# Decoder layer on eight cores: key tiles of a step in one exponential, value rows scaled, first two slots and norms reordered

## The edit

Five parts. (1) Heads 3 to 7: where a step has two key tiles over the same queries, both go through one exponential over four banks with one bias. The bias difference between the tiles, a factor per head and parity of the tile, is taken out of the exponent and put on the value rows when they are evicted from PSUM, and on the ones column, which GpSimd now writes into a value buffer when its head changes; the factor is chosen so that the column's value is close to it in bf16. By the plan 456 of the 817 steps are such. (2) Evictions of values are thus multiplications with a broadcast operand, all on VectorE. (3) In a norm, variance plus epsilon moves from GpSimd to VectorE; the last copy of an own tile's norm in the prologue moves to ScalarE; norms aren't placed close to the end of a head. (4) The planner ends a head in two bookings (E0, added), waits in its order for stored keys and values to land, and books longer stores before 320 us. (5) Slot 1's own keys, values and queries are made in slot 1, halo and memory work is moved, row loads of slot 1 and the weight casts start later (80 instead of 64 us), and a cast waits for the cast three before it.

```diff
@@ plan
+def merged_step(s):
+    return s.h >= EXACT and len(s.tiles) == 2 and len({(t.lo, t.hi) for t in s.tiles}) == 1
...
+    if s == 1:
+        return out + [("q", s, 0)]
...
+def lead_late(s):
+    out = [("k", s, "oth", 0), ("k", s, "own", 0)] + [("v", s, "own", tt) for tt in range(4)]
+    for hp in range(1, 4):
+        out += [("k", s, "oth", hp), ("k", s, "own", hp)] + [("q", s, hp)] * (hp < 3)
+    return out
...
-        out = (lead_ln(0, "halo") + [("uh", g) for g in range(4)] + [("mk", hd) for hd in range(4)]
-               + [("mv", 0), ("mv", 1)])
+        out = ([("mk", hd) for hd in range(4)] + [("mv", 0), ("mv", 1)] + lead_ln(0, "halo")
+               + [("uh", g) for g in range(4)])
...
-CAST_FROM, CAST_EVERY, CAST_LANDS = 64.0, 6.4, 12.0
+CAST_FROM, CAST_EVERY, CAST_LANDS = 80.0, 6.4, 12.0
+EARLY, KV_LANDS, NCAST = 320.0, 4.0, 3
...
+            if self.attention and self.head_ends - CLEAR < self.t:
+                at = 1e9
...
-        end = self.issue_dma(t, ("st", what), 2.2, 2 if what[0] == "k" else 1)
+        end = self.issue_dma(t, ("st", what), 5.0 if t < EARLY else 2.4, 2 if what[0] == "k" else 1)
...
     def value_time(self, s):
-        at = self.done["p", s.no]
+        at = max(self.done["p", s.no], self.landed(s, "v"))
...
         t = self.book("dve", self.t + 0.27, ("E0", j, h))
-        d["acc"] = t - DVE_TIME["E0"] + 1.15
+        d["acc"] = t
+        t = self.book("dve", t, ("added", j, h))
...
                 if prev is not None:
+                    while self.t + SLACK < max(self.done["exp", prev.no], self.landed(s, "k")):
+                        self.force = self.landed(s, "k") > 1e8
+                        if not self.urgent() and not self.fill():
+                            self.t += 0.05
+                    self.force = False
                     self.t = max(self.t, self.done["exp", prev.no])
...
@@ TensorE
                 if s.use == 0:
                     e.wait_ge(S["vb", vk], N["vb", vk][s.load])
+                    e.wait_ge(pool, nPOOL["scales", P.scaled_by(s.load)])
@@ ScalarE and VectorE
         elif kind == "v":
-            copy(store_tile(e, item)[:, :], psum(item))
+            _, s, st, tt = item
+            out = store_tile(e, item)[:, :].rearrange("p (h x) -> p h x", h=HEADS)
+            e.wait_ge(pe, nPE[item])
+            f0 = ((st == "own") * 2 + tt % 2) * HEADS
+            e.tensor_tensor(out=out, in0=psum(item).rearrange("p (h x) -> p h x", h=HEADS),
+                            in1=vscale[:, f0:f0 + HEADS].unsqueeze(2).to_broadcast([128, HEADS, DV]), op=ALU.mult).then_inc(sem, 1)
+            tally.mark(("read", item))
...
+                if merged_step(s):
+                    t = s.tiles[1]
+                    col = (((s.j - t.si) * 2 + (t.st == "own")) * 4 + t.kt) * HEADS + s.h
+                    e.wait_ge(pe, nPE["scores", s.no, 1])
+                    e.activation(out=pt[:, :, :].rearrange("p a (c q) -> p (a c) q", c=2)[:, :, t.lo:t.hi],
+                                 in_=ps[:, 0:2048].rearrange("p (g q) -> p g q", g=4)[:, :, t.lo:t.hi],
+                                 func=AF.Exp, bias=bmt[:, col:col + 1], scale=1.0).then_inc(act, 1)
+                    nACT.mark(("exp", s.no, 0))
+                    nACT.also(("exp", s.no, 1))
+                    continue
...
@@ norms: VectorE, then GpSimd
+            e.wait_ge(dve, nDVE[("aggr",) + key])
+            e.tensor_scalar(out=mv[:, 2:3], in0=mv[:, 1:2], scalar1=LN_EPS if key[0] == "ln" else 4.0 * LN_EPS, scalar2=None,
+                            op0=ALU.add).then_inc(dve, 1)
+            nDVE.mark(("var",) + key)
...
-                e.tensor_scalar(out=mv[:, 2:3], in0=mv[:, 1:2], scalar1=LN_EPS if key[0] == "ln" else 4.0 * LN_EPS,
-                                scalar2=None, op0=ALU.add).then_inc(pool, 1)
@@ GpSimd
+            if CASTNO[c] >= NCAST:
+                old = CASTS[CASTNO[c] - NCAST]
+                e.wait_ge(S["cast", old], N["cast", old]["all"])
             e.dma_start(out=dst, in_=src).then_inc(S["cast", c], 16)
...
+            elif kind == "scales":
+                i = item[1]
+                h = LOADS[i][1]
+                if i == 0:
+                    e.wait_ge(S["const"], N["const"]["all"])
+                if i >= NVB:
+                    e.wait_ge(pe, nPE["values", LOADS[i - NVB][4].no])
+                e.tensor_copy(out=vbufs[i % NVB][:, :, DV:VCOL], in_=vones[:, h * 8:(h + 1) * 8].unsqueeze(2)).then_inc(pool, 1)
+                nPOOL.mark(item)
@@ tables
-                        bm[:, back, st, kt, h] = SLOPES[h] * (np.arange(128) + 128.0 * m - 512.0)
+                        bm[:, back, st, kt, h] = SLOPES[h] * (np.arange(128) + 128.0 * m - 512.0) - math.log(fac[st, kt % 2, h])
```

More of the change, by code:

```diff
@@ L2 @@
 import contextlib
+import math
 import numpy as np
@@ L66, in mark, with also @@
             self.at[key] = self.n
+    def also(self, key):
+        self.at[key] = self.n
     def __getitem__(self, key):
@@ L201, in lead_next @@
     own = lead_ln(s, "own")
-    return (own[:2] + braid(own[2:], [("v", s, "oth", tt) for tt in range(4)])
-            + [("v", s, "own", tt) for tt in range(4)]
-            + [("k", s, st, hp) for hp in range(4) for st in ("oth", "own")] + [("q", s, hp) for hp in range(3)])
+    out = own[:2] + braid(own[2:], [("v", s, "oth", tt) for tt in range(4)])
+    if s == 1:
+        return out + [("q", s, 0)]
+    return out + [("v", s, "own", tt) for tt in range(4)] + [("k", s, st, hp) for hp in range(4) for st in ("oth", "own")] + [("q", s, hp) for hp in range(3)]
+def lead_late(s):
[3 more added lines that the diff above has]
+    return out
 def lead_period(j):
@@ L213, in lead_period @@
         out = out[:k] + own[:2] + out[k:] + own[2:]
+    if j == 1:
+        out = lead_late(1) + out
     if j == 0:
@@ L297, in overtakes @@
 def overtakes(b, a):
+    if b[0] == "ln" and a[0] in ("k", "q", "v") and a[1] == 1:
+        return True
     if a[0] == b[0] or a[0] not in ("ms", "mo", "msum", "mb", "pmap", "T", "ln", "y", "z"):
@@ L303, in overtakes @@
     if b[0] == "ln":
-        return a[0] in ("ms", "mo", "msum", "mb", "pmap")
+        return a[0] in ("ms", "mo", "msum", "mb", "pmap", "y", "z") or (a[0] in ("k", "q", "v") and a[1] == 1)
     if a[0] == "ln":
@@ L454, in ready @@
             at = max(at, self.soonest("row") + LANDS["row"], self.soonest("xn") - 3.0)
+            if item[1:3] == (0, "halo") and len(self.starts) < 2:
+                at = 1e9
+            if item[1:3] == (1, "oth"):
+                at = max(at, self.end_prologue + 8.0 + LANDS["row"])
+            if self.attention and self.head_ends - CLEAR < self.t:
+                at = 1e9
         if kind == "uh":
@@ L547, in empty @@
         at, _ = self.lines["dve"].place(t, took)
-        if kind in ACT_TIME:
+        if kind in ACT_TIME and kind != "v":
             also, _ = self.lines["act"].place(t, ACT_TIME[kind])
@@ L707, in scores, with landed @@
         self.done["p", s.no] = ready
+    def landed(self, s, what):
+        if s.tiles[0].si < s.j or s.use:
+            return 0.0
+        if what == "k":
+            return max(self.done.get(("st", ("k", s.j, st, s.h // 2)), 1e9) for st in ("own", "oth")) + KV_LANDS
+        return max(self.done.get(("st", ("v", s.j, st, tt)), 1e9) for st in ("own", "oth") for tt in range(4)) + KV_LANDS + 1.0
     def value_time(self, s):
-        at = self.done["p", s.no]
+        at = max(self.done["p", s.no], self.landed(s, "v"))
         if s.first:
@@ L849, in run @@
                 if i == 0 or s.h != self.steps[j][i - 1].h:
-                    while self.t < self.done["qdup", j, s.h // 2]:
+                    self.force = True
+                    while self.t < self.done.get(("qdup", j, s.h // 2), 1e9):
+                        assert self.t < 5000.0, self.lead
                         if not self.urgent() and not self.fill():
                             self.t += 0.05
+                    self.force = False
                 if prev is not None:
+                    while self.t + SLACK < max(self.done["exp", prev.no], self.landed(s, "k")):
+                        self.force = self.landed(s, "k") > 1e8
+                        if not self.urgent() and not self.fill():
+                            self.t += 0.05
+                    self.force = False
                     self.t = max(self.t, self.done["exp", prev.no])
+                k = next(n for n in range(i, len(self.steps[j])) if self.steps[j][n].last) - i
+                self.head_ends = self.t + 2.8 * (k + 1) if j < LAST else 1e9
                 self.scores(s)
@@ L858, in run @@
                     while self.t + SLACK < self.value_time(prev):
+                        self.force = self.value_time(prev) > 1e8
                         if not self.urgent() and not self.fill():
[L860 removed]
+                            if not self.force:
+                                break
+                            self.t += 0.05
```

(54 more changed lines are left out.)

55 lines of the change are left out of this document (31 added, 24 removed), and 6 rows, old and new, of the table DVE_TIME.

## The program it belongs to

```python
h = layer_norm(x, ln_in_g, ln_in_b)
proj = h @ w_in     # pool u|pool z|diff q|diff k|diff v|diff z|mem q|mem z|3 merge gates
# A: trailing means over 2/4/8/16 positions, minus the token, group map, scale, * silu(z)
# B: differential attention, 8 heads, 2 softmax maps each, 32 wide; values 64 wide
sc = einsum('bqhcd,bkhcd->bhcqk', q_blk, k) * 32 ** -0.5
sc = where(dist >= 0, sc - slope[h] * dist, -inf)      # slope[h] = 2 ** -(h + 1)
p = softmax(sc, axis=-1)
att = einsum('bhqk,bkhe->bqhe', p[:, :, 0] - lam * p[:, :, 1], v)
att = rms_norm(att, diff_norm_g) * (1.0 - lam_init)    # * silu(z)
# C: attention of 4 heads into 256 memory tokens, * silu(z)
merged = sum(sigmoid(gates + b_gate) * (branches @ w_branch))
out = layer_norm(2 ** 0.25 * h + merged @ w_out, ln_out_g, ln_out_b)
```

## The kernel as it stood

| | before |
|---|---|
| time, median of 3 | 2558.63 us (2551.04 to 2564.27) |
| the profiled execution | 2565.89 us, span of the slowest core 2564.2 us |
| cores | 2536.9 to 2564.2 us, granted clock 0.937 to 0.943 |
| busy | PE 84%, ACT 67%, DVE 43%, POOL 21% |
| chain that ended last | PE 62%, issue 10%, DVE 10%, DMA 6%, ACT 6%, POOL 5% |
| lines on that chain | exponential L1447 5%; POOL L1836 2%; POOL L1840 2% |

### Its profile

One profiled execution on the slowest core, in us unless ns is written; L12 is line 12 of the kernel. 1 busy time (PEld: TensorE's weight loads), 2 busy tenths in 40 slices (PEclk: granted clock), 3 DMA queues, 4 the chain that ended last, 5 costly groups with the idle time before them and its releaser, 6 DMA issues.

```text
span 2564.2 us, 65967 instructions; the slowest of 8 cores (2536.9 to 2564.2 us)
## 1 busy us (share of the span) xinstructions
PE 2164.6 (84%) x22232; PEld 1075.3 (42%) x22232; DVE 1112.9 (43%) x1768; ACT 1728.4 (67%) x2080; POOL 529.6 (21%) x536
## 2 busy tenths in 40 slices
PE   3666688899788997899978899988999998998994
PEld 1333344444344443444434444444444444444442
DVE  5372534532565326643274425354453235325314
ACT  1353467577566785677756787856778877887880
POOL 3231213221221112211122112112211112122112
PEclk9788899899899998899998999988999999999996
DMA  8687978787553456544644546444553464454441
GB/s 207 142 203 175 213 157 176 192 184 172 167 165 112 109 140 185 159 122 116 184 140 120 149 123 193 131 110 141 165 170 103 127 182 119 114 155 132 112 137 66
DMA packets 411563, 382.56 MB, mean 149 GB/s; under 512 B 251952, under 2 KB 318896, under 8 KB 405040
## 3 DMA queue, kind: packets, MB, share of 16 engines
q1 hardware_dynamic: 403824, 352.08, 48.6%
q0 software_dynamic: 7424, 26.25, 7.5%
HBM read 336.45 MB, written 83.76 MB: 164 GB/s over the span
## 4 chain that ended last, share of the span: by engine, by line
PE 62%; issue 10%; DVE 10%; DMA 6%; ACT 6%; POOL 5%; SPq 1%; DVEq 0%; POOLq 0%; ACTq 0%
PE ps L1185 37%; PE ps L1258 12%; PE ps L1226 9%; ACT sb_pt L1447 5%; POOL sb_mvr L1836 2%; POOL sb_mvr L1840 2%; DMA vd<-sb_sto 1%; PE ps L1237 1%; DMA hres<-sb_row 1%; DVE sb_stt L1488 1%; DVE sb_stt L1490 1%; DMA sb_vbuf<-vd 1%; PE ps L1280 1%; DVE sb_fb L1749 1%; DMA sb_kbuf<-ktd 1%
## 5 line engine op out<-in xcount | busy, mean ns | idle before, releaser
L1447 ACT ACTIVATE sb_pt<-ps,sb_small 128x1024 bf16<-128x1024 f32 (+3 forms) x1604 | 1461.1, 962 | 547.3 <-PE ps L1226 253.9
L1185 PE MATMUL ps<-sb_xTt,sb_wr 128*128 128x512 bf16 x2592 | 655.8, 385 | 38.4 <-DVE sb_fb L1749 7.4
L1258 PE MATMUL ps<-sb_vbuf,sb_pt 128*128 128x65 bf16 x10580 | 482.1, 197 | 72.7 <-DVE sb_maps L1554 52.4
L1258 PEld LDWEIGHTS ps<-sb_vbuf,sb_pt 128*128 128x128 bf16 x10580 | 387.5, 99 | 237.8 <-issue 234.2
L1226 PE MATMUL ps<-sb_QX,sb_kbuf 32*128 32x512 bf16 (+3 forms) x1600 | 289.3, 356 | 90.4 <-ACT sb_pt L1447 64.1
L1185 PEld LDWEIGHTS ps<-sb_xTt,sb_wr 128*128 128x128 bf16 x2592 | 226.8, 99 | 270.8 <-issue 76.6
L1226 PE MATMUL ps<-sb_QT,sb_kbuf 32*128 32x512 bf16 (+3 forms) x1608 | 288.4, 353 | 40.3 <-ACT sb_pt L1447 35.4
L1757 DVE SCALAR_TENSOR_TENSOR sb_fb<-sb_fb,ps 128x512 f32<-128x512 f32 x192 | 131.8, 687 | 298.3 <-PE ps L1185 228.0
L1185 PE MATMUL ps<-sb_xT,sb_wr 128*128 128x512 bf16 x768 | 206.1, 405 | 8.0 <-DVE sb_zs L1663 3.1
L1185 PE MATMUL ps<-sb_Ot,sb_wbr 128*128 128x512 bf16 x736 | 189.2, 381 | 4.4 <-DVE sb_fb L1749 2.5
L1836 POOL TENSOR_SCALAR sb_mvr<-sb_mvr 128x1 f32<-128x1 f32 x100 | 81.7, 817 | 511.3 <-DVE sb_mvr L1493 511.1
(11 more groups left out here) (126 smaller groups left out, 2283.6 us busy)
## 6 DMA issues: line engine op xcount, KB each, us to landing
sb_wr<-wbf_cb SPq DMA_DIRECT2D x412, 256.0 KB, 3.3
sb_kbuf<-ktd SPq DMA_DIRECT2D x218, 128.0 KB, 3.5
sb_vbuf<-vd SPq DMA_DIRECT2D x218, 128.0 KB, 4.5
sb_wbr<-wbf_br SPq DMA_DIRECT2D x64, 384.0 KB, 3.7
sb_row<-x_own SPq DMA_DIRECT2D x32, 512.0 KB, 6.7
sb_row<-x_oth SPq DMA_DIRECT2D x32, 512.0 KB, 6.4
hres<-sb_row SPq DMA_DIRECT2D x32, 512.0 KB, 4.8
sb_wv<-wbf_out SPq DMA_DIRECT2D x16, 1024.0 KB, 8.3
```

The lines of the kernel that those rows point to most:

```text
L1185: ins = e.matmul(bank(k, n), lhsT=pairs[i][0], rhs=pairs[i][1], start=(i == 0), stop=(i == len(pairs) - 1))
L1258: ins = e.matmul(ps[:, a0:a0 + VCOL], lhsT=pt[:, t.kt % 2, c * 512 + qb * 128:c * 512 + (qb + 1) * 128], rhs=vb[:, kv, :], start=(s.first ...
L1447: e.activation(out=pt[:, par, :].rearrange("p (c q) -> p c q", c=2)[:, :, t.lo:t.hi], in_=ps[:, 2 * par * 512:(2 * par + 2) * 512].rearran ...
```

## Timing with the edit

New time over old: 0.9941, so faster.

The changed kernel takes 2542.97 us (median of 6 runs, 2535.2 to 2546.91) against 2557.26 us of the kernel before: ratio 0.9941, 95% interval 0.9918 to 0.9964. That is about 15 us faster where 62 were forecast, and outside the range. Ratios and traces here are from undisturbed executions; times in us from ratios are worked out with 2557 us.

What follows compares the result with a forecast made beforehand. TensorE bounds the kernel from 640 us on; early slots wait for data. 2558.6 - 30 (early) - 15 (exponentials) - 15 (head ends) - 12 (norms) + 10 (additions) = 2497 us, range 2450 to 2550.

Steps and rivals of the forecast that it cites:

- Early waits: Early slots: later casts, at most three in flight, and planned waits for stored rows shorten two DMA waits; 30 us off.
- Exponentials: ScalarE, 456 merged steps: 119 us off ScalarE, but only 15 us off the kernel, as PE has filling work.
- Head ends: TensorE's 52.4 us wait for maps of the head before: norms kept away and honest booking take 15 us off.
- Norm chain: Norms: an 817 ns operation becomes a short VectorE one; 2% of the chain there, mostly exchangeable; 12 us off.
- Additions: Value evictions ScalarE can't share, ones column on GpSimd ahead of value products, weights arriving later: 10 us added.
- The way in which I said that the time could end on the other side: Slots 0 and 1: late, chained casts hold back weights; early waits grow 60 us, about 2587 us; slower 0.08.

## Review

### Why the prediction was wrong

The direction was right (0.9941 of the kernel before), the size was not: 15 us instead of 62. The main cause: the first three slots of the eight, from which 30 us were expected, gave nothing. TensorE's idle time in them rose from 115 to 124 us and slot 3 starts 6 us later; all of the gain lies in slots 3 to 7, where the idle time fell from 209 to 185 us. Besides, about 1% hangs on two parts of the new order: with the norms' distance to head ends undone, or the new plan undone, the changed kernel was 25 to 27 us faster.

**Early waits, forecast 30 us less: the step that failed.** Later casts of the weights, at most three in flight, and slot 1's own keys and values made in slot 1 were to shorten two DMA waits of 21 and 22 us. Those two pieces did go, but TensorE's waits for keys, values and queries ahead of slot 3 rose from 33.8 to 45.4 us, and slot 3 starts at 657 instead of 651 us, with 44 matmuls less done (core 1). Slot 0 lost 22 us and slots 1 and 2 gained 30: the work was moved. The change took no bytes away (382.58 MB against 382.56), and the DMA share stays between 0.72 and 0.82 in these slots. What the bytes cost was measured: with the casts shrunk to 64 columns in the same order, which computes with wrong weights, slot 3 started 35 us earlier and the kernel took 0.977 of the time before. The order counts as well, and the new one was a bad one: with the same casts and bytes but both new rules for placing norms undone (their distance to head ends, and their right to overtake gates' products), those waits were 22 us and slot 3 started at 646 us.

**Exponentials, forecast 15 us: mis-sized twice.** I took the part of an exponential that doesn't depend on size, 260 ns, from the means of two forms (1024 columns 1112 ns, 512 columns 686), and so 119 us off ScalarE. But two exponentials issued back to back overlap. The timeline of ScalarE in the kernel before, and then in the changed one (start, length; x2 is two instructions):

```profile
1402.09 2.12 ACT L1447 ACTIVATE sb_pt<-ps,sb_small 128x1024 bf16<-128x1024 f32 x2 [0.63 <-PE ps L1226]
```

```profile
1400.80 1.97 ACT L1532 ACTIVATE sb_pt<-ps,sb_small 128x2048 bf16<-128x2048 f32 x1 [0.81 <-PE ps L1304]
```

Two of 1.11 us each end 2.12 us after the first began, so merging saves 0.15 us a step, 70 us of ScalarE in 456 steps (busy with exponentials 1461.1 before, 1390.7 after) and not 119.

The Trainium skill, "ScalarE: Activation LUTs", section "What ACT_TABLE_LOAD costs", says that ACTIVATEs issued back to back overlap by about 93 ns and gives about 1990 ns for 2048 elements. The traces here agree closely: 0.10 us of overlap and 1966 ns.

What reached the end depends on the order around it: alone on the kernel before the merged exponential gave nothing (0.9991, 0.9974 to 1.0007); taken out of the changed kernel with the order kept, the time rose by 1.0%, 26 us. The forecast of 15 us lay between the two, and no single number is right.

**Head ends, forecast 15 us: the wait went, the time didn't follow.** TensorE's wait for the maps of the head before fell from 54 to 30 us over the kernel, more than forecast, but its wait for exponentials rose from 102 to 147 us. Keeping norms away from head ends didn't pay: with norms allowed there again, the kernel took 0.984 of the time before, 27 us less than the changed one, plus or minus 12. The wait for exponentials in slots 3 to 7 then was 92 us instead of 105, so the distance explains only a part of that rise. Why it costs stays open. An obvious reading is that norms held back also hold back the transposes and projections behind them, with which TensorE fills the exponentials. The traces don't bear this out: with the second new norm rule undone too, by which norms may overtake gates' products, the time was the same, but all waits of TensorE in slots 3 to 7 came to 175 us as in the changed kernel (176). There, by the medians of the cores, 12 us of the gain lay ahead of slot 3 and 9 behind it, most of these in slot 4, which took 327 instead of 335 us with the same matmuls at a clock of 0.96 instead of 0.94.

**The new plan costs too, and the two don't add.** With slot 1's keys, values and queries made in slot 0 again, the casts as before and no waits for stored rows in the plan (of any slot), the kernel took 0.9843 of the time before; with the norms' placing undone as well, 0.9856. So either undoing gives back about 1%, and both no more. In the first of the two 12 of 17 us behind the start of slot 3 lie in slot 5, with the same number of matmuls and a clock of 0.97 instead of 0.95. Which placement of which norm or projection is at fault stays open; the order is static, each rule moves everything behind it, and since the gains fall in other slots each time, all of either 1% may be luck of the order.

**Norm chain, forecast 12 us.** With variance plus epsilon back on GpSimd the kernel took 0.9984 of the time before instead of 0.9941, 11 us more, plus or minus 12. That allows the forecast and nothing alike. The reason given for it missed: of the 817 ns that were to leave GpSimd only 0.27 us did, since the power that stays takes 1428 ns instead of 883.

**Additions, forecast 10 us.** Not measured by themselves. In the kernel before with the merged exponential, the scaled values and the ones column alone, slot 3 started 12 us later (663 instead of 651), with slots 3 to 7 9 us shorter; what of this the value evictions or the ones column cost isn't shown.

**The sum.** The merged exponential (26 us in this order) and perhaps the norm chain (11, not settled) are on one side, the new placings (22 to 27) on the other. That would leave 10 to 15, but the terms are not independent: the merged exponential without the rest gave nothing. The way in which I said that the time could end on the other side was early waits that grow, as casts that start later hold back the weights. The waits did grow, by 12 us and not by 60, but not by that way: from the first exponential on TensorE waited at most 2.6 us for weights.

### What to carry to other kernels

Where transfers are busy eight tenths of the time, ask of a reordering how many bytes it removes; if none, the wait may only move, and a run with the bytes taken away shows what is to be had. When a rule takes a wait away from a static order, count the waits of the same engine for everything else, before and after, and its idle time by stage. Before you put 1% down to one rule of such an order, undo another rule too: here either undoing gave 1% and both together gave no more. And compare how much work lies behind a point in time, not only when it is reached: equal starts of slot 3, with the new plan and with the old one, hid 78 matmuls, up to 17 us of work.

### What the runs showed of the hardware

- Two exponentials of 1024 columns issued back to back take 2.12 us from the first's start to the second's end, 0.10 us less than the sum of their lengths (1.11 us each); one of 2048 takes 1.97 us.
- A power of 128x1 on GpSimd took 883 ns behind another GpSimd operation on the same tile (817 ns), and 1428 ns when that operation, an addition, had moved to VectorE, where it takes 153 ns. The pair on GpSimd was 1700 ns, so the move took 272 ns off GpSimd; with both on GpSimd in the new order they took 1019 and 744 ns. The profile calls spans on this engine rough.

```profile
L1598 DVE TENSOR_SCALAR sb_mvr<-sb_mvr 128x1 f32<-128x1 f32 x100 | 15.3, 153 | 11.9 <-DVE sb_mvr L1595 1.6
```

- The granted clock didn't simply follow the idle time of TensorE: in slot 1, with 51 instead of 34 us idle, it was 0.87 instead of 0.90; in slot 0, with 42 instead of 53 us idle, it was 0.77 instead of 0.79. With equal work in a later slot it was 0.95 in one order (slot of 369 us) and 0.97 in another (357 us), so a change of order can move a slot by 2 to 3% with idle time of 39 against 37 us. The clock is a mean over stretches at its two levels (1.2 and 2.4 GHz).
